# The first layer's shift and scale in two halves of the width, with two convolution tiles half projected in between

**Profiler page.** The page is one execution under the profiler, slowest core; times in us unless marked ns, Lnnn a source line. Parts: engine busy times, 40 slices in busy tenths (PEclk is TensorE's granted clock), DMA queues, the critical chain, the costliest instruction groups (busy, mean ns, idle before and its releaser), DMA issues.

```text
span 1828.5 us, 27090 instructions
## 1 busy us (share of the span) xinstructions
PE 1612.8 (88%) x9896; PEld 940.0 (51%) x9897; DVE 648.2 (35%) x1643; ACT 311.3 (17%) x709; POOL 219.8 (12%) x346
## 2 busy tenths in 40 slices
PE   5999999999789999999796899899879979877784
PEld 3555446744456556665453444575446546444442
DVE  2094655633722222222122776652531111111113
ACT  4111116721200000000000401372200000000000
POOL 0000001000012222222121000000012112111111
PEclk9999999999889999999999899999979999999997
DMA  9458156011569999899998702302479999999996
GB/s 384 177 209 362 64 221 284 2 70 69 229 261 426 427 425 426 347 426 425 426 425 360 300 0 91 140 1 75 173 298 425 425 427 426 426 426 426 426 427 253
DMA packets 55001, 530.70 MB, mean 290 GB/s; under 512 B 11124, under 2 KB 11796, under 8 KB 25504
## 3 DMA queue, kind: packets, MB, share of 16 engines
q1 hardware_dynamic: 37760, 492.29, 64.2%
q0 software_dynamic: 14432, 27.15, 4.0%
q10 hardware_dynamic: 2752, 10.49, 1.5%
HBM read 520.88 MB, written 26.28 MB: 299 GB/s over the span
## 4 chain that ended last, share of the span: by engine, by line
PE 63%; DMA 26%; DVE 7%; ACT 2%; issue 1%; ACTq 0%; SPq 0%; POOLq 0%; DVEq 0%
PE ps L945 24%; DMA ring<-in_e_down_dram 15%; PE ps L663 10%; DMA ring<-in_e_up_dram 9%; PE ps L696 8%; PE ps L891 5%; PE ps L742 3%; PE ps L790 3%; PE ps L811 2%; PE ps L613 2%; DMA r<-y_dram 1%; PE ps L933 1%; PE ps L635 1%; PE ps L982 1%; DVE r L1544 1%
## 5 line engine op out<-in xcount | busy, mean ns | idle before, releaser
L945 PE MATMUL ps<-ring,r 128*64 128x256 f32 (+1 forms) x3888 | 531.9, 428 | 69.0 <-DMA ring<-in_e_up_dram 30.9
L945 PEld LDWEIGHTS ps<-ring,r 128*64 128x64 f32 x3888 | 310.3, 138 | 274.9 <-issue 128.4
L945 PE MATMUL ps<-r 128*64 128x256 f32 (+1 forms) x1768 | 240.8, 425 | 28.2 <-DMA r<-in_e_up_dram 12.3
L1541 DVE TENSOR_TENSOR r<-r,ps 128x128 f32<-128x128 f32 x142 | 34.5, 285 | 533.0 <-PE ps L945 533.0
L945 PEld LDWEIGHTS ps<-r 128*64 128x64 f32 x1768 | 143.2, 138 | 117.7 <-issue 54.4
L663 PE MATMUL ps<-r,ring 128*128 128x512 f32 (+1 forms) x480 | 176.8, 527 | 3.7 <-ACT r L1684 2.1
L696 PE MATMUL ps<-ring,r 128*128 128x512 f32 (+1 forms) x384 | 160.2, 572 | 0.0
L891 PE MATMUL ps<-ring,r 128*128 128x512 f32 x320 | 143.0, 603 | 0.8 <-DVE r L1337 0.8
L663 PEld LDWEIGHTS ps<-r,ring 128*128 128x128 f32 x480 | 90.7, 191 | 91.3 <-issue 80.0
L1561 DVE TENSOR_TENSOR r<-ps,r 128x512 f32<-128x512 f32 x71 | 49.1, 692 | 210.0 <-PE ps L945 210.0
L1855 ACT ACTIVATE r<-ps 128x256 f32<-128x256 f32 x71 | 27.2, 383 | 548.2 <-PE ps L945 548.2
(11 more groups left out here) (219 smaller groups left out, 1300.3 us busy)
## 6 DMA issues: line engine op xcount, KB each, us to landing
ring<-in_e_up_dram SPq DMA_DIRECT2D x44, 2048.0 KB, 34.3
ring<-in_e_down_dram SPq DMA_DIRECT2D x44, 2048.0 KB, 34.6
ring<-in_e_gate_dram SPq DMA_DIRECT2D x43, 2048.0 KB, 32.0
ring<-in_w_mod_dram SPq DMA_DIRECT2D x24, 2048.0 KB, 17.6
r<-in_e_gate_dram SPq DMA_DIRECT2D x20, 2048.0 KB, 35.0
r<-in_e_up_dram SPq DMA_DIRECT2D x20, 2048.0 KB, 37.3
r<-in_e_down_dram SPq DMA_DIRECT2D x20, 2048.0 KB, 37.3
ring<-in_w_in_dram SPq DMA_DIRECT2D x8, 2048.0 KB, 20.5
```

The lines of the kernel that those rows point to most:

```text
L945: mm = pe.matmul(ps[g * B:(g + 1) * B, bank, 0:width], x, w[:, k, g * width:(g + 1) * width], start=(k == first), stop=(k == last), tile_p ...
```

**Old kernel.**

| | before |
|---|---|
| time, median of 3 runs | 1830.86 us (1826.96 to 1831.9) |
| profiled execution: time, span | 1830.12 us, 1828.5 us |
| TensorE matmul busy | 1612.8 us (88%) |
| VectorE, ScalarE busy | 648.2 us, 311.3 us |
| chain of waits: TensorE, DMA | 63%, 26% |
| DMA, mean over the span | 290 GB/s |
| from 80 to 90 us: TensorE busy, DMA | 10.00 us, 2 GB/s |

**Reference program.**

```python
for l in range(DEPTH):
    mod = jax.nn.silu(c) @ mod_w[l] + mod_b[l]
    mod_c = jax.nn.silu(c_ctx) @ mod_w[l] + mod_b[l]
    sh1, sc1, g1, sh2, sc2, g2 = jnp.split(mod[:, None, :], 6, axis=-1)
    csh1, csc1, cg1, csh2, csc2, cg2 = jnp.split(mod_c, 6, axis=-1)
    hx = rms_norm(x, norm1_g[l]) * (1 + sc1) + sh1
    hc = rms_norm(ctx, norm1_g[l]) * (1 + csc1) + csh1
    xa_b, xa_c, xa_x, xb_u, xq_g, xk_g, xv_g, xq_w, xk_w, xv_w = split_proj(hx @ w_in[l])
    ca_b, ca_c, ca_x, cb_u, cq_g, ck_g, cv_g, cq_w, ck_w, cv_w = split_proj(hc @ w_in[l])
    ...
```

**Change tried.** The four chunks that make shift and scale are stored in HBM in another order (chunk 1 and chunk 2 change places), so that chunks 0 and 1 together give the first halves of shift and scale, chunks 2 and 3 the second halves. The `w_in` chunk of tiles 6 to 9 is loaded after chunk 1 instead of after chunk 3. TensorE forms the sums of chunks 0 and 1 and turns them, projects tiles 6 and 7 over the first four slices of the width, with the sums and turns of chunks 2 and 3 in between, and then takes up the remaining four slices of each tile in its place. VectorE and ScalarE scale the first four slices after chunk 1 and the others after chunk 3. Besides, the copies of chunks 1 and 3 get a home of their own, VectorE's share of a transposed tile is copied one tile earlier, the small `row` loads go one place later, and the router's weights are loaded after the first projected tile. The core of the diff:

```diff
-    steps, mod = mod[:MOD_FIRST], mod[MOD_FIRST:]
+    steps, mod = mod[:2] + [("first", 6)] + mod[2:MOD_FIRST], mod[MOD_FIRST:]
...
+MOD_PLACE = (0, 2, 1, 3)
...
-    if kind == "conv":
+    if kind in ("first", "conv"):
         first = 768 if n >= 6 else 512 if n >= 4 else 0
...
         def mod_home(n):
 
+            if n in (1, 3):
+                return r3[:, 0:512]
             return mod_row[:, :] if n < MOD_LATE else late_rows[:, n - MOD_LATE, :]
...
-                    if layer == 0 and j == MOD_FIRST:
+                    if layer == 0 and j == MOD_FIRST + 1:
                         for m in range(DEPTH):
                             sp.dma_start(row[:, m, :], rows[m].partition_broadcast(P)).then_inc(rows_in, 16)
...
+            def conv_first_half(ct, streams):
+
+                wait_chunk(0, chunk_index(0, ("conv", ct)))
+                w = chunk_ap(0, chunk_index(0, ("conv", ct)))
+                col = ct * P - chunk_of(0, ("conv", ct))[2]
+                for j, t0, tn in streams:
+                    for k in range(KD // 2):
+                        if ct == 6 and j == 0:
+                            h1_slice_ready(k)
+                        pe.matmul(ps[:, (ct % 2) * 2 + j, 0:tn], w[:, k, col:col + P],
+                                  h1T[:, t0 // P:(t0 + tn) // P, k, :], start=(k == 0), stop=False)
+
+            def start():
+
+                h1_transposes(0, 0, NT)
+                mod_sums(0)
+                mod_sums(1)
+                mod_turn(0)
+                mod_turn(1)
+                pe.wait_ge(h1_act, NT)
+                pe.wait_ge(h1_vec, NT)
+                conv_first_half(6, streams_of(0))
+                mod_sums(2)
+                conv_first_half(7, streams_of(0)[:1])
+                mod_turn(2)
+                mod_sums(3)
+                conv_first_half(7, streams_of(0)[1:])
+                mod_turn(3)
...
                 for j, t0, tn in streams_of(layer):
-                    for k in range(KD):
+                    for k in range(KD // 2 if layer == 0 and at < 2 else 0, KD):
...
-                        if i >= 3:
-                            turn_half(i - 3)
-                    for i in range(NT - 3, NT):
+                        if i >= 2:
+                            turn_half(i - 2)
+                    for i in range(NT - 2, NT):
                         turn_half(i)
-                    mod_copy(0, 0, MOD_FIRST, turned_bank(0), MOD_FIRST)
-                    ve.wait_ge(mod_ready, 1)
-                    amplitude(layer)
-                    ve.wait_ge(h1_act, NT)
-                    ve.wait_ge(h1_vec, NT)
-                    for k in H1_BY_VECTOR:
...
+                    for half in range(2):
+                        for place in (half, 2 + half):
+                            mod_copy(0, place, place + 1, turned_bank(0), 2 * half + 2)
+                        ve.wait_ge(mod_ready, 2 * half + 2)
+                        amplitude(layer, half * KD // 2, (half + 1) * KD // 2, 2 * half + 2)
+                        if half == 0:
+                            ve.wait_ge(h1_act, NT)
+                            ve.wait_ge(h1_vec, NT)
+                        for k in H1_BY_VECTOR:
+                            if k // (KD // 2) != half:
+                                continue
...
+                    for half in range(2):
+                        mod_sums(2 * half)
+                        mod_sums(2 * half + 1)
+                        modulate_slices(half)
...
+                else:
+                    po.wait_ge(conv_psum[0], 1)
                 po.dma_start(router_w[:, :, :], w_router[layer].rearrange("(k p) n -> p k n", p=P)).then_inc(router_in, 16)
...
+    mod_order = _np.r_[0:512, 1024:1536, 512:1024, 1536:6 * D]
...
-        "w_mod": columns_by_partition(a["mod_w"], *range(512, 6 * D + 1, 512)),
+        "w_mod": columns_by_partition(a["mod_w"][:, :, mod_order], *range(512, 6 * D + 1, 512)),
```

More of the change, by code:

```diff
@@ L620, in mod_turn @@
                 for t in range(4):
-                    at = 8 * turned_before(n) + 2 * t
-                    mm = pe.matmul(ps[:, turned_bank(n), at:at + 2], mod_row[:, t * P:(t + 1) * P], cst("select"),
+                    at = 8 * (4 * (n // 12) + MOD_PLACE[n % 12]) + 2 * t
+                    mm = pe.matmul(ps[:, turned_bank(n), at:at + 2], mod_home(n)[:, t * P:(t + 1) * P], cst("select"),
                                    start=True, stop=True)
@@ L674, in qk_transposes @@
                     pe.wait_ge(mod_rows, MOD_CONV)
-                    pe.wait_ge(mod_ready, 2)
+                    pe.wait_ge(mod_ready, 5)
                 bank = qkT_bank(u)
@@ L821, in attention @@
                 if layer == 0:
-                    pe.wait_ge(mod_ready, 3)
+                    pe.wait_ge(mod_ready, 6)
                     pe.wait_ge(mod_rows, MOD_LATE)
@@ L1006, in _ @@
                 turned = None
-                started = False
+                if layer == 0:
+                    start()
                 for kind, n in steps_before_attention(layer):
[L1009 to L1013, removed]
+                    if kind == "first" or kind == "mod" and n < MOD_FIRST:
+                        continue
                     if kind == "conv":
@@ L1031, in _ @@
                     if kind == "mod" and n < MOD_LATE:
-                        if n == 0:
-                            h1_transposes(0, 0, NT)
                         if n == MOD_CONV:
@@ L1058, in settle, with amplitude @@
                 ve.wait_ge(vec, steps[0] - back)
-            def amplitude(layer):
+            def amplitude(layer, first, end, ready):
                 for j in range(2):
-                    ins = nc.vector.scalar_tensor_tensor(out=amp[:, j, :], in0=mod[:, layer, KD:2 * KD, j],
-                                                         scalar=1.0, in1=sml(layer, "norm1"), op0=ALU.add, op1=ALU.mult)
+                    ins = nc.vector.scalar_tensor_tensor(out=amp[:, j, first:end], in0=mod[:, layer, KD + first:KD + end, j],
+                                                         scalar=1.0, in1=sml(layer, "norm1")[:, first:end],
+                                                         op0=ALU.add, op1=ALU.mult)
                     ins.then_inc(amp_ready[layer], 1)
-                ve.wait_ge(amp_ready[layer], 2)
+                ve.wait_ge(amp_ready[layer], ready)
             def mod_copy(layer, first, end, n, turned):
@@ L1120, in tokens_in @@
                         scale_tokens(layer, i)
-                        if i >= 3:
-                            turn_half(i - 3)
-                    for i in range(NT - 3, NT):
+                        if i >= 2:
+                            turn_half(i - 2)
+                    for i in range(NT - 2, NT):
                         turn_half(i)
-                    mod_copy(0, 0, MOD_FIRST, turned_bank(0), MOD_FIRST)
-                    ve.wait_ge(mod_ready, 1)
-                    amplitude(layer)
-                    ve.wait_ge(h1_act, NT)
-                    ve.wait_ge(h1_vec, NT)
-                    for k in H1_BY_VECTOR:
[L1131 to L1134, removed]
+                    for half in range(2):
[8 more added lines that the diff above has]
+                            if k // (KD // 2) != half:
+                                continue
+                            for j, a, b in ((0, 0, XT), (1, XT, NT)):
+                                ins = nc.vector.tensor_scalar(h1T[:, a:b, k, :], h1T[:, a:b, k, :], amp[:, j, k:k + 1],
+                                                              mod[:, layer, k, j:j + 1], ALU.mult, ALU.add)
+                            ins.then_inc(h1_vec, 1)
                     return
-                ve.wait_ge(mod_ready, 3)
-                amplitude(layer)
+                ve.wait_ge(mod_ready, 6)
+                amplitude(layer, 0, KD, 2)
                 for n in range(NT + 2):
@@ L1693, in turn_half, with modulate_slices @@
                                ps_flat[:, at:at + 512]).then_inc(h1_act, 1)
[L1695 to L1699, removed]
+            def modulate_slices(half):
+                ac.wait_ge(amp_ready[0], 2 * half + 2)
+                if half == 0:
+                    ac.wait_ge(h1_act, NT)
+                    ac.wait_ge(h1_vec, NT)
                 for k in H1_BY_SCALAR:
+                    if k // (KD // 2) != half:
+                        continue
                     for j, a, b in ((0, 0, XT), (1, XT, NT)):
@@ L1715, in mod_sums @@
                 ac.wait_ge(mod_psum[n // 12], n % 12 + 1)
-                if n - 1 in MOD_TURNED:
+                if n < MOD_FIRST:
+                    if n >= 2:
+                        ac.wait_ge(mod_turned, n - 1)
+                elif n - 1 in MOD_TURNED:
                     ac.wait_ge(mod_turned, turned_before(n))
@@ L1887, in _ @@
                     tokens_in(layer)
-                started = layer > 0
+                else:
+                    for i in range(NT + 2):
```

(13 more changed lines are left out.)

**Estimate beforehand.** The prediction took TensorE to bound the first layer's projections. From 1830.9 us it took off 4 us gained at the start and added 12 us lost to late loads, giving about 1838.5 us, range 1833 to 1843.

**Outcome.** New time over old: 1.0044, so close to no change.

The changed kernel takes 1838.31 us (median of 6 runs, 1836.22 to 1839.84), the kernel before 1830.18 us in the same comparison: a ratio of 1.0044, 95% interval 1.0032 to 1.0057, or 8.1 us more (5.9 to 10.4). The profiled execution of the changed kernel, the fastest of its six, took 1836.22 us with a span of 1834.6 us.

A forecast was written before the change was run, and what follows sets the result against it.

The forecast's parts named there:

- The held-back load: After tile 9: chunk 7's load held back, tile 0's weights queued behind; tile 0 starts 13.5 to 14 us later.
- The 12 us lost: Between tiles 9 and 0: tile 0 starting 13.5 to 14 us after tile 9 instead of 1.85, 12 us lost.
- The 4 us gained at the start: First layer's first projections: with half projections, tile 7 ends near 64.4 us instead of 68.2, 4 us gained.
- The sum: Whole kernel: 1830.9 us, minus 4 gained, plus 12 lost, given as about 1838.5 us.
- The strongest other way: Whole kernel: 1831 us if start gains 6 to 7 us, both loads land within 8; chance within 0.3% 0.21.
- That the loss reaches the end: After tile 0: TensorE has no slack until 256 us and expert loads wait for it, so 12 us lost persists.

**Why the prediction was right about the time, and which of its terms were mis-sized.**

The main cause of the slower time is the place in the ring of six buffers through which all these weights go. The convolution weights of tiles 6 to 9, now loaded earlier, sit in place 2, which is released only when tile 9, the last of the four, is projected. The load that needs this place is that of modulation chunk 7, TensorE's next work, with the weights of tile 0, the tile after, behind it on the same queue. That load waited 60.0 us and TensorE then stood; from the end of tile 9 to the end of tile 0 it took 27.3 us instead of 12.4. With only the places in the ring put back and the rest of the change kept, the kernel took 1825.89 us, 0.9969 of the kernel before, while the change as made took 1.0044. With the earlier load alone put into the kernel before, the time was 1.0093 of it.

Point by point:

- **The held-back load** was predicted: that chunk 7's load would wait for tile 9, and that TensorE would stand for it and for tile 0's weights. Tile 0 was forecast to start 13.5 to 14 us after tile 9; it started 13.9 us after (100.85 - 86.91). The number is in part luck, as two steps missed in opposite directions: the first transfer landed 7.6 us after issue, not 8.5, and the second 6.3 us after the first, not 4.5 to 5. In the kernel with the earlier load alone and in the changed kernel with matmuls in the wait, tile 0's weights landed 12.5 us after issue instead of 13.5. The Trainium skill, "DMA: Bandwidth & Descriptors", section "Anatomy of one DMA — SWDGE (gpsimd) path", gives a transfer issued on the GpSimd path as about 2.0 us plus its bytes at 436 GB/s; for 2 MB that is an estimate of 6.8 us, and the 7.6 us of this trace, for a load that SyncE issued, lie 0.8 above it.
- **The 12 us lost** were too few: 15.0 were lost in the profiled execution. The wait itself cost the 12.1 us that were forecast; the prediction put the clock after it at nothing. With TensorE busy 3.64 us out of ten, the granted clock fell to 0.50, and tile 0 took 13.40 us instead of 10.52. With matmuls put into the wait the clock stayed at 1.00, tile 0 took 10.48 us beside the same loads, and the kernel was 3.7 us over the kernel before instead of 8.1. The Trainium skill, "TensorE: Matmul & The Clock Gate", section "What's actually happening", says that the slow clock is the default and that activity lifts it; the two traces agree, at 0.50 and 1.00 from 90 to 100 us. This part of the loss is not fixed: with the earlier load alone in the kernel before, TensorE stood about as long (12.9 us between the two tiles), and tile 0 still took only 10.59 us, as the clock was up again when it began.
- **The 4 us gained at the start** were mis-sized too, and put down to the wrong part. Tile 7, the second projected, ended 6.0 us sooner, not 4. The prediction counted from the end of the transposes as it was before, 27.4 us, and took no notice of VectorE's copies coming one tile earlier; with them the transposes end at 22.8 us. These copies alone, in the kernel before, brought the time to 0.9972 of it (1825.96 us). The 4 us were meant to come from the halves, counted from the end of the transposes to the end of tile 7; there it took 39.3 us (62.15 - 22.83) against 40.8 before (68.19 - 27.38), so 1.5 us. The halves were priced with 5.3 us for each half tile; the second half of tile 6 took 7.09 us here, with a granted clock of 0.63 from 48 to 50 us and 0.52 from 50 to 52 us.
- **The sum** was given as 1838.5 us, and the time was 1838.3. That is luck: the terms as written (1830.9, 4 gained, 12 lost) add up to 1838.9, the gain was 2 us larger than forecast and the loss 3 us larger, and the two errors nearly cancel.
- **The strongest other way** was that the time would stay at 1831 us if the start gave back 6 to 7 us while both loads landed within 8 us. Its first half came, with 6.0 us; its second did not, as tile 0's weights took 13.5 us.
- **That the loss reaches the end** held, but not to the microsecond. The profiled execution is 9 us behind at the end of tile 0 and 6.1 us at the end of the kernel. In the stretch from 260 to 280 us the kernel before was granted a clock of 0.91 and from 380 to 400 us 0.83, the changed one 1.00 in both; its other five runs were 1.9 to 3.6 us slower than the profiled one. That the clock accounts for the 3 us is argued from these windows, not shown by a run.

What the halves are worth is left open. With the places in the ring put back, the change takes 1825.89 us, and the kernel before with VectorE's earlier copies alone 1825.96; each ratio is known to about 0.15%, so a gain or a loss of 3 us could hide between them. The halves bring a second wait of 1.6 us for the scaling, and the traces show that the clock can fall after each: with the places put back both halves of tile 6 took 7.09 us.

**What to carry to other kernels.**

In a ring of buffers that one queue fills in order, moving a load forward also moves its buffer: ask which later load inherits that place, when the place is released, and what stands behind it in the queue. A long-held buffer should be inherited by the load that is needed last, and an earlier load can keep its old place, as with the places put back here (1825.89 us instead of 1838.31). When a change has several parts, time the smallest of them alone: here three lines about copies, alone, brought the kernel to 1825.96 us, a gain that was thought to be that of the new schedule.

**What the runs showed of the hardware that was not expected.**

Matmuls of the same shapes came in two lengths within one stage. The two half projections of tile 6, 16 instructions each, took 5.40 and then 7.09 us in the changed kernel, 7.09 and 7.09 us with the places in the ring put back, and 7.09 and then 5.40 us in the kernel with the matmuls in the wait, whose start is the same as the changed kernel's. The granted clock goes with the length: in the kernel with the matmuls it was 0.63 and 0.51 from 30 to 34 us, in the slow first half, and 1.00 from 50 to 54 us, in the fast second one; in the changed kernel it was 1.00 from 30 to 34 us, and 0.63 and 0.52 from 48 to 52 us. TensorE had waited the same 1.6 us for the scaling ahead of each of them, so the same wait was followed by a lower clock in one trace and not in the other. These steps of 1.7 us move tile 9, which ended at 86.91, 88.99 and 86.79 us in the three kernels. A single trace of this stretch is good to about 2 us and no better.

Filling an idle wait with matmuls whose result nobody reads made the kernel faster: 3.5 us less from the end of tile 9 to the end of tile 0 in the trace, with the granted clock at 1.00, and 1.002 of the kernel before instead of 1.0044. The filling was not free. The eight matmuls ahead of chunk 7's sum ended before that chunk had landed (TensorE still waited 1.15 us), but the four behind it held up tile 0 by up to 0.5 us: it started at 100.18 us, when its weights had been there since 99.7 (issued at 87.18, landed 12.5 us later).
